# A short second sequence runs as a 17th tile of the mixer, mask constants are built in an earlier stage, and its cross-attention is done with the plain weights

## The diff under test

- memory_pass works for the prompt alone: the second kvT, qk and vo go, and the loads of the caches. The wqT fills come first, w_q is loaded in 8 blocks of 512 KB with a semaphore each, w_v has buffers of its own, and w_o goes into the buffers of w_k when those are read. VectorE's norm of the memory stands after its 4th emptied fill.
- MixerConstants: masks, vectors, eps and the sample's input states are made and loaded during memory_pass (GpSimd behind the identity, SyncE behind the loads of w_v).
- The mixer runs once, with 17 tiles. Tile 16 is the sample, padded to 128 tokens: its loads bring 32 columns, and `pads` on GpSimd fills the rest with 0 or 1 (7 memsets, after body 14 and after y_rwkv and wkv1 of tile 14). SyncE's sample_in waits for `padded`. Tiles 14, 15 and 16 are written out; tile 15 now has a next tile. States of prompt and sample are separate buffers; both are turned and stored at the end (10 stores, after `turned_out` reaches 4).
- w_out is loaded in the mixer, after sample_rest, in 16 blocks of 512 KB, one by one.
- y_rwkv0 is split: heads 0 to 3 behind `kv0`, heads 4 and 5 behind `rhs1`, heads 6 and 7 behind `sa1`; `sa` has a buffer for each chunk.
- attend_pass for the sample loads w_q, w_o and the cached keys and values (10 MB in all), turns the keys, and computes q, scores, read and product with w_o directly.

```diff
-mixer_pass(nc, "mixp", TP, P, 64, pc, 0, h_ends, ...)
-            mixer_pass(nc, "mixs", TS, TS, TS, pc, TP, ..., ahead, ahead_in)
-            attend_pass(nc, "atts", TS, TS, yt[1], ..., weights, ahead_in, None)
+        constants = MixerConstants(nc, ctx, a, 64, sample_in)
+        memory_pass(..., mem_k, mem_v, qk, vo, over, constants)
+        ahead = [(w_out[:, k, :], a["w_out"][0, k * P:(k + 1) * P, :]) for k in range(YT)]
+        mixer_pass(nc, "mixp", TP, TS, P, 64, ..., constants, (prompt_out, sample_out), ahead, ahead_in, w_at)
+    attend_pass(nc, TS, yt[1], ..., w_out, w_at, ahead_in, 16 * YT, a["mem_w_q"], a["mem_w_o"], a["cache_mem_k"], a["cache_mem_v"])
 # memory_pass
-        fills = [("memT", m) for m in range(MT)]
+        fills = [("wqT", k) for k in range(KT)]
+        fills += [("memT", m) for m in range(MT)]
         fills += [("kv", (a, m)) for a in range(2) for m in range(MT)]
-        fills += [("wqT", k) for k in range(KT)]
-        for g in range(2):
-            fills += [("kvT", (g, a, m)) for a in range(2) for m in range(MT)]
-            fills += [("qk", (g, k)) for k in range(KT)]
-            fills += [("vo", (g, k)) for k in range(KT)]
+        fills += [("kvT", (a, m)) for a in range(2) for m in range(MT)]
+        fills += [("qk", k) for k in range(KT)]
+        fills += [("vo", k) for k in range(KT)]
+            mixer_constants.load(sync)
+            sync.wait_ge(filled, at[("kv", (0, MT - 1))] + 1)
+            sync.dma_start(wo[:, :, :], rows_of(w_o)).then_inc(wo_in, 16)
 # mixer_pass, SyncE
+            i = PROMPT - NB
+            at_tile(i)
+            sync.wait_ge(padded, 7)
+            sample_in()
+            store(i, i % NB)
+            sync.wait_ge(stored, 16 * (i + 1))
+            sample_rest()
+            one_by_one(ahead, ahead_in, 0)
+            i = PROMPT - 1
+            store(i, i % NB)
+            sync.wait_ge(turned_out, 4)
 # mixer_pass, TensorE, chunk k
+                    if k:
+                        outputs_rwkv(k - 1, range(4, 6))
                     pe.wait_ge(*v_s.at(f"rhs{k}_{rows[-1].start}"))
                     ...
                     last.then_inc(*pe_s.did(f"sa{k}"))
+                    if k:
+                        outputs_rwkv(k - 1, range(6, HEADS)).then_inc(*pe_s.did(f"y_rwkv{k - 1}"))
                     ...
                     last.then_inc(*pe_s.did(f"kv{k}"))
+                    if k < NCH - 1:
+                        outputs_rwkv(k, range(0, 4))
 # attend_pass, TensorE
+            pe.wait_ge(w_out_in, w_out_count)
+            pe.wait_ge(yt_loaded, 16)
+            product(yt_in, w_out, YT).then_inc(mixed, 1)
+            for m in range(MT):
+                for c in range(KT):
+                    last = pe.transpose(..., keys[:, m, c * P:(c + 1) * P], ident[:, :])
+                last.then_inc(keys_turned, 1)
+            pe.wait_ge(hx_made, 1)
+            turn(2, hx).then_inc(hx_turned, 1)
+            for c in range(KT):
+                for k in range(KT):
+                    last = pe.matmul(ps[:, 2, c * T:(c + 1) * T], wq[:, k, c * P:(c + 1) * P], hxT[:, k, :], ...)
+            for h in range(MEM_HEADS):
+                for d in range(2):
+                    last = pe.matmul(ps[0:T, 4 + h // 2, ...], qT[:, 2 * h + d, :], keysT[:, 2 * h + d, :], ...)
+            turn(6, e).then_inc(probs_turned, 1)
+            for c in range(KT):
+                for m in range(MT):
+                    last = pe.matmul(ps[:, 3, c * T:(c + 1) * T], values[:, m, c * P:(c + 1) * P], pT[:, MT * (c // 2) + m, :], ...)
+            product(oT, wo, KT).then_inc(attended, 1)
 # attend_pass, VectorE: first
+            for m in range(MT):
+                vec.wait_ge(keys_turned, m + 1)
+                vec.tensor_copy(keysT[:, :, m * P:(m + 1) * P], ...).then_inc(keysT_made, 1)
             vec.wait_ge(gains_in, 32)
```

More of the change, by code:

```diff
@@ L1634, in _ @@
             load_in(0, 0, 0)
-            for dst, src in weights[:len(weights) // 2]:
-                sync.dma_start(dst, src).then_inc(weights_in, 16)
             load(0, 0, 0)
-            if state_in is not None:
-                for dst, src in state_views(state_in):
-                    sync.dma_start(dst, src).then_inc(states_in, 16)
-            for dst, src in ahead:
-                sync.dma_start(dst, src).then_inc(ahead_in, 16)
-            if TILES > 1:
-                load_in(1, 1, 0)
-                load(1, 1, 0)
-                with sync.Fori(0, TILES // NB - 1) as n:
-                    for j in range(NB):
-                        tile(n, j, True)
@@ L1649, in _ @@
-            for j in range(NB):
-                tile(TILES // NB - 1, j, False)
-            sync.wait_ge(stored, 16 * TILES)
-            sync.wait_ge(turned_out, 2)
-            out = [(src, dst) for dst, src in state_views(state_out)]
+            load_in(1, 1, 0)
+            load(1, 1, 0)
+            with sync.Fori(0, PROMPT // NB - 1) as n:
+                for j in range(NB):
+                    tile(n, j)
+            i = PROMPT - NB
+            at_tile(i)
+            sync.wait_ge(padded, 7)
@@ L1655, in _ @@
+            out = []
+            for s, state, turned in zip(states_out, states, turns):
+                out += [(dst, src) for src, dst in state_views(s, state[2], turned)]
             for dst, src in out:
@@ L1727, in _ @@
             g_f.start(pool)
-            each_tile(pool, front, body)
+            each_tile(pool, front, body, pads)
         @block.scalar
         def _(act):
-            for dst, src in weights[len(weights) // 2:]:
-                act.dma_start(dst, src).then_inc(weights_in, 16)
-            act.wait_ge(weights_in, 16 * len(weights))
+            act.wait_ge(constants.made, 1)
             load_ln_and_exp(nc, act)
@@ L1781, in front, with body @@
                 front_norm_exp()
-            def body(j, n, more):
+            def body(j, n, more, now, coming):
                 def level(m):
@@ L2410, in _, with memory_pass @@
             each_tile(vec, front, body)
-            vec.wait_ge(turn_pe, 2 if state_in is not None else 1)
-            for k in range(2):
-                vec.tensor_copy(turn[:, k, :, :].rearrange("p q v -> p (q v)"), ps[:, k, 0:4 * HEAD]).then_inc(turned_out, 1)
-def memory_pass(nc, mem_prompt, mem_g, w_k, w_v, w_q, w_o, g_pre_x, cache_k, cache_v, mem_k, mem_v, qk, vo, over):
+            for n, turned in enumerate(turns):
+                vec.wait_ge(turn_pe, n + 2)
+                for k in range(2):
+                    vec.tensor_copy(turned[:, k, :, :].rearrange("p q v -> p (q v)"), ps[:, 2 * n + k, 0:4 * HEAD]).then_inc(turned_out, 1)
+def memory_pass(nc, mem_prompt, mem_g, w_k, w_v, w_q, w_o, g_pre_x, mem_k, mem_v, qk, vo, over, mixer_constants):
     MT = MEM_LEN // P
@@ L2632, in attend_pass @@
-        o = sb("o", [TT, D_MODEL])
-        small = sb("small", [TT, 8])
-        mx = sb("mx", [TT, 3, MEM_HEADS])
+            return ctx.enter_context(nc.semaphore(f"atts_{name}"))
+        ctx.enter_context(nc.allow_non_contiguous_dma(reason="a vector over channels, once"))
+        wq = sb("wq", [P, KT, D_MODEL])
+        wo = sb("wo", [P, KT, D_MODEL])
+        keys = sb("keys", [P, MT, D_MODEL])
+        values = sb("values", [P, MT, D_MODEL])
+        keysT = sb("keysT", [P, KT, MEM_LEN])
@@ new lines, in _ @@
+            last.then_inc(scored, 1)
+            pe.wait_ge(probs_made, 1)
+            turn(6, e).then_inc(probs_turned, 1)
+            pe.wait_ge(values_in, 16)
+            pe.wait_ge(pT_made, 1)
+            for c in range(KT):
+                for m in range(MT):
+                    last = pe.matmul(ps[:, 3, c * T:(c + 1) * T], values[:, m, c * P:(c + 1) * P], pT[:, MT * (c // 2) + m, :],
+                                     start=m == 0, stop=m == MT - 1)
+            last.then_inc(read, 1)
```

702 lines of the change are left out of this document (325 added, 377 removed), and 2 rows, old and new, of the table STEPS.

## The computation

```python
p = rms_norm(x, g_pre) @ w_in                     # 1024 -> 6536 columns, split in 11
ya = rg_lru(conv(xa)) * silu(ga)                  # branch a
yb = rwkv7(pb, wkv state) * silu(gb)              # branch b: S = S*w + sa(x)kk*a + v(x)k
yc = rms_norm((ssd_scan(xbc, dt) + d*xs) * silu(z))  # branch c, chunks
yd = rms_norm(hgrn2(qd, fd, id)) * silu(gd)       # branch d, chunks
y = concat(ya, yb, yc, yd) @ w_out
x = x + rms_norm(y, g_post)
hx = rms_norm(x, g_pre_x)
q = hx @ w_q; o = softmax(q k^T / 16) v           # 4 heads of 256, memory of 256 tokens
x = x + rms_norm(o @ w_o, g_post_x)
```

## Baseline

| | us |
|---|---|
| median of 3 runs | 3552.79 |
| profiled execution, its own time | 3551.45 |
| its span, first to last instruction | 3549.7 |
| project_pass | 1331.3 |
| memory_pass to the first instruction of mixp | 221.1 |
| mixp to its first product | 25.3 |
| mixp from there to y_rwkv of tile 15 | 958.9 |
| stores of the prompt's states | 9.3 |
| mixs, one tile of 32 tokens, with its start and its stores | 116.5 |
| atts | 92.7 |
| out_pass and cross_pass | 794.6 |

### Its profile

One profiled execution on the slowest core, in us unless ns is written; L12 is line 12 of the kernel. 1 busy time (PEld: TensorE's weight loads), 2 busy tenths in 40 slices (PEclk: granted clock), 3 DMA queues, 4 the chain that ended last, 5 costly groups with the idle time before them and its releaser, 6 DMA issues. The chain is left out here.

```text
span 3549.7 us, 72166 instructions
## 1 busy us (share of the span) xinstructions
PE 3155.1 (89%) x30544; PEld 2728.8 (77%) x30544; DVE 1651.0 (47%) x2533; ACT 927.2 (26%) x1784; POOL 330.3 (9%) x402
## 2 busy tenths in 40 slices
PE   5999999999999997958888888888467899969998
PEld 5999999999999994637777777777451688858886
DVE  7675555565244441425556555655220433244443
ACT  3475444432122210002222222222110211121111
POOL 5000000000000000122122212221200000000000
PEclk9999999999999998979999999999758899979999
DMA  4111332222552226333242323232150333332221
GB/s 112 34 42 44 102 108 85 89 84 75 65 96 96 96 84 225 143 122 87 71 106 68 102 65 100 74 102 64 34 203 17 114 123 123 109 142 72 71 68 44
DMA packets 401268, 325.23 MB, mean 92 GB/s; under 512 B 92560, under 2 KB 367248, under 8 KB 399984
## 3 DMA queue, kind: packets, MB, share of 16 engines
q1 hardware_dynamic: 374272, 304.16, 29.1%
q0 software_dynamic: 4608, 16.78, 1.2%
q10 hardware_dynamic: 22128, 0.35, 0.4%
HBM read 192.77 MB, written 128.48 MB: 90 GB/s over the span
## 5 line engine op out<-in xcount | busy, mean ns | idle before, releaser
L1116 PE MATMUL in_ps<-in_hT_high,in_w_high 128*128 128x420 f32 x2080 | 752.1, 362 | 8.3 <-POOL in_hT_low L501 8.3
L1116 PE MATMUL in_ps<-in_hT_high,in_w_low 128*128 128x420 f32 x2080 | 735.6, 354 | 0.0
L1116 PE MATMUL in_ps<-in_hT_low,in_w_high 128*128 128x420 f32 x2080 | 735.5, 354 | 0.0
L1116 PEld LDWEIGHTS in_ps<-in_hT_high,in_w_high 128*128 128x128 f32 x2080 | 392.5, 189 | 33.7 <-issue 22.1
L1116 PEld LDWEIGHTS in_ps<-in_hT_low,in_w_high 128*128 128x128 f32 x2080 | 391.9, 188 | 13.0 <-issue 6.4
L1116 PEld LDWEIGHTS in_ps<-in_hT_high,in_w_low 128*128 128x128 f32 x2080 | 392.2, 189 | 7.3
L3007 PE MATMUL mixo_ps<-mixo_w_high,mixo_y_high 128*128 128x512 f32 x512 | 158.8, 391 | 17.7 <-DVE mixo_w_low L2983 17.7
L3007 PE MATMUL mixo_ps<-mixo_w_low,mixo_y_high 128*128 128x512 f32 x512 | 158.5, 391 | 0.0
L3007 PE MATMUL mixo_ps<-mixo_w_high,mixo_y_low 128*128 128x512 f32 x512 | 158.4, 391 | 0.0
L2175 DVE TENSOR_TENSOR mixp_qi<-mixp_ps,mixp_eye 128x256 f32<-128x256 f32 x160 | 65.5, 422 | 194.9 <-PE mixp_ps L1844 192.8
L94 ACT ACT_TABLE_LOAD x52 | 66.7, 1283 | 321.0 <-DMA mixp_gains<-in_ssd_norm_g_dram 235.6
(11 more groups left out here) (592 smaller groups left out, 5945.1 us busy)
## 6 DMA issues: line engine op xcount, KB each, us to landing
pc<-in_outs SPq DMA_DIRECT2D x270, 208.0 KB, 2.0
in_w_tile<-in_w_in_dram SPq DMA_DIRECT2D x52, 512.0 KB, 4.0
mixp_rw_in<-pc SPq DMA_DIRECT2D x16, 1024.0 KB, 6.2
mixo_y_in<-yt SPq DMA_DIRECT2D x16, 1024.0 KB, 6.1
mixp_gate_io<-pc SPq DMA_DIRECT2D x48, 256.0 KB, 2.8
mixp_hg_in<-pc SPq DMA_DIRECT2D x16, 768.0 KB, 4.9
yt<-mixp_gate_io SPq DMA_DIRECT2D x16, 768.0 KB, 4.6
pc<-in_full SPq DMA_DIRECT2D x8, 1040.0 KB, 6.2
```

Source lines behind the costliest of these rows:

```text
L1116: last = pe.matmul(o, left(a, k), right(b, k), start=p is passes[0], stop=p is passes[-1])
```

## On the chip

Run time went down by 3.4%.

The changed kernel takes 3434.37 us (median of 4 runs, 3430.62 to 3438.23), beside 3554.2 us of the kernel before (4 runs, 3548.97 to 3558.67): a ratio of 0.9663, 95% interval 0.9645 to 0.9682. The forecast was 3446, in a range of 3420 to 3468, and faster with a chance of 0.97. The gain was forecast as 105.6 us and is 119.8. The measured time lies 12 us under the forecast, within the whole range and outside the likeliest one of 3437 to 3455. Terms that are off stand against each other in it, so the stages are what to look at.

What follows compares the result with a forecast made beforehand. Passes stand strictly behind one another, touched stretches nearly TensorE work or waiting for a start; -74.0 - 6.4 - 2.0 - 47.4 + 24.2 = -105.6 from 3551.45 gives 3446, likeliest 3437 to 3455, whole range 3420 to 3468.

Steps and rivals of the forecast that it cites:

- Rival 1: In atts, narrow products for q, scores or values get full clock: 10 to 21 us less, say 3429; chance 0.25.
- Memory pass, -74.0: In memory_pass, second round, wait for w_v and wqT leave the path, against a later start: 74.0 us less.
- Inside are: Parts of memory_pass's saving: second round -61.4, w_v wait -7.95, half clock -1.9, wqT -7.15, later start +6.5.
- Rival 3: In memory_pass, transposes in blocks behind loads do not raise the clock: +1.9 twice, kvT +3.6, about 3453; chance 0.07.
- Start, -6.4: Mixer start: with vectors and masks done earlier and xbc at 3.5 us less, 18.9 us instead of 25.3.
- Interleaving: In the mixer, y_rwkv0's products moved into gaps before sa1 and kv1: 2 us less; bounds 12 saved to 2 lost.
- The 17th tile, -47.4: Sample as last mixer tile: period 60.6, late data 2.7, end +5.8, minus mixs 116.5: 47.4 us less.
- Rival 2: Load chains longer than medians (xbc, sample_in, w_out): together +12 to +14 us, 3459; chance 0.13.
- atts, +24.2: In atts, q, scores and values computed with plain weights for the sample: 24.2 us more in sum.
- (b): In atts, q = hx @ w_q as 64 narrow products, 128 records at half clock: 28.2 us.
- (e): In atts, the values: 32 records at 0.22, 7.0 us, and a copy of 0.5.
- (d): In atts, scores: 16 records of 256 columns at half clock, 6.9 us, for 16.19 before.

Runs made afterwards that it cites:

- memory_first: Changed kernel with the two memT fills ahead of the eight wqT, and VectorE's norm of the memory first: 3437.11 us, ratio 0.9689.
- changed_again: The changed kernel run once more, unaltered, as control: 3438.9 us, ratio 0.9678.
- pads_early: Changed kernel with GpSimd's seven memsets of the sample ahead of its levels for tile 15: 3433.97 us, ratio 0.9679.
- wide_q: Changed kernel with q of the sample computed with hx as the weight and w_q moving, then turned: 3430.56 us, ratio 0.9668.
- shifted changed kernel: Changed kernel with 32 unread products on TensorE ahead of the mixer's loop: 3438.26 us, ratio 0.9675.
- the three edits: Changed kernel with memT ahead of wqT, the sample's memsets early, and q with hx as the weight: 3421.31 us, ratio 0.9636.

## Review

### Why the prediction was right, and where its terms were off

The direction and the savings came as forecast. The closeness of the total is in part luck: the stages missed by +1.4, +5.1, +1.4, -26.9, -2.4 and +6.3 us, and the largest of these is in nothing that the change aims at. The result is also 5 us from Rival 1's 3429, whose mechanism did not come: q ran at half clock.

**Memory pass, -74.0 against -68.9.** The mechanism and nearly all of the sum are right (the parts listed behind "Inside are" make 71.9; the rest is that the first round before took more than the 61.4 of the second). The step that failed is "wqT needs 7.15 us and memT 3.65, and both fit under these loads". They fit on TensorE, but VectorE empties every fill: eight copies of 1.2 us, two norms and two memT stand in a row from 1343.42 until 1357.54, behind the first block of w_q. memory_first shows that the load would have come only 1 us earlier, 23.7 us behind the first load and not 21.3. So "387 GB/s" from the first load on was too quick as well: DMA moves 260 and 298 GB/s in the 4 us from 1334 and from 1338, and 410 only behind that, so 7.2 MB are moved 21.1 us behind the first load (341 GB/s in the mean), and then come 2 us of landing. That w_k's other half and w_v, issued right behind, take a part of the bandwidth is likely and was not tried. The rest of the 5 us is the lower clock at the two restarts (56.78 for 55.4, 29.55 for 27.87), less 1.3 at the stage's end.

**The clock after transposes.** TensorE's clock rose here too while only transposes ran: PEclk 0.50 from 1344 to 1347 and 0.96 in the stretch 1347 to 1350, with 29 of them in 3.00 us. By the rule of the Trainium skill ("TensorE: Matmul & The Clock Gate", Part 4: PE-mode transpose) it would not have; the trace disagrees for these transposes, whose records are MATMULs of f32. So Rival 3's reason did not come, and kvT ran at full clock (3.68 us). Two of its three prices were paid all the same, as the clock fell around the waits for VectorE: the products with w_k start at PEclk 0.50 and those of qk at 0.63, which costs some 1.4 and 1.7 us.

**Start, -6.4 against -5.0.** xbc took 3.3 as forecast; the first load, dt_in, took 3.3 instead of 1.6. In changed_again the start is 18.4, a hair under the forecast 18.9.

**Interleaving, "0.12 us a tile, some 2 us in 17 tiles".** Mis-sized. "TensorE waits for wkv0 anyway" was the wrong reading: in the kernel before TensorE has no wait for wkv0 at all, while the changed kernel has one of 0.25 us in 16 tiles. The 24 products had been longer than VectorE's step, so half of them could go from the chain into the two gaps of 0.61 us, which is worth 1.0 us a tile in TensorE's waits. How much of it reaches the total is not settled. The changed kernel's medians give 9 us, within the stated bounds (12); the kernel before gives 3, and there its periods with a turn grew by 2.0. A difference in the periods without a turn (55.7 to 55.3, and 56.7 to 56.2) is no evidence: a single period of 60.6 makes the second, and kernels with the same order differ by as much.

**The 17th tile, -47.4.** From b_key of tile 14 to that of tile 15 it is 55.5 us, and from there to that of the sample 65.4, where 60.6 and 2.7 were forecast. 6.8 of it are the stall that was put at 2.7, just outside its bounds of 0 and 6. Of the 4.1 us too few, 2.2 are the load chain: 13.8 us to the last issue and 2.2 to the landing make 16, where I had 13.8 in all. The rest is that the product was due earlier: without a stall, in pads_early, it comes 8.4 us behind b_key and not 10.7. This much of Rival 2 came; xbc and w_out were in time. The gap between y's store and atts is 13.9 us, 15.1 forecast. pads_early shows the stall's cause and takes it away.

**What was missing from the sum: the tiles' periods.** The forecast took them as given, and named only a longer mixer as a sign of being wrong; it was shorter. Of the 27 us, some 22 are in the first 14 periods, which fell from 821.7 to 797.6 us in all where 2 were forecast. The six of them that hold a turn of the hardware loop cost 62.3 us before and 58.2 in the changed kernel, 24 us together. Another 5 are the period of tile 14, without a turn: 60.6 before and 55.5 now (57.4 to 59.1 in the three other unshifted kernels of that family, 54.3 to 56.2 in the changed one's). And part is the draw of two profiles: over the kernels whose mixer is the same, it takes 1082.8 to 1084.8 before and 1008.4, 1023.7, 1016.4 and 1015.0 in the changed kernel, changed_again, memory_first and wide_q, so the surplus is 12 to 27 us.

In a period with a turn TensorE is busy for 51.9 us before and 50.3 in the changed kernel, in the mean, at PEclk 0.92 to 0.94 and 0.94 to 1.00; so 1.6 of the 4 us are less busy time, at a higher clock, and 2.5 less idle time. The longest wait in such a period is for GpSimd's levels (about 4 us) in four of six before, with "issue" beside it; in the changed kernel it is "issue" in five of six, up to 3.6 us, and GpSimd's levels in one. "Issue" says that TensorE waited for nothing that the profile shows. That its own instructions come late there is the likely reading, and not shown.

Shown: unread instructions ahead of the loop shorten the mixer of the kernel before by 19 us, shift the periods with a turn by -1.0 and by about +1.5 us each, and change what ends the waits in them. Shown too: the split order does not shorten them in the kernel before (64.3 for 62.3). Not shown: that all 4 us are a matter of place. The shifted changed kernel stays at 60.2, below every kernel of the other family (61.3 to 64.3). What the rest is stays open; masks and tiles lie elsewhere in SBUF, and that was not tried alone.

**atts, +24.2 against +21.8.** Right by its steps: (b) 27.49 for 28.2, (e) 7.01 for 7.0, and half clock through (b), as Rival 1 would not have it. (d) was 5.83 for 6.9, as the clock rose within it (PEclk 0.72 from 2588 to 2591). The estimate from the Trainium skill ("TensorE: Matmul & The Clock Gate", LDWEIGHTS (loading the stationary operand)), 13.7 us, does not hold at this clock: PEld was busy for the same 14.00 us with 67 loads, 0.209 each.

**out_pass and cross_pass, "not touched, so I cost them at nothing": +6.3.** This step is wrong. Its inputs come "from the same buffers" only by name: w_out, and w_low which is made in its place, moved from byte 16512 to 163808, and what is allocated behind it moved as well. The three kernels with w_out at the bottom have 794.2 to 794.7 us, the eleven profiles with it at the top 800.6 to 804.1, in either family. Neither alignment nor w_high's place mends it; the place of y's buffers, which moved in all eleven, was not tried alone, and why the top is slower is open.

Rivals 4 and 5 did not happen: w_out's last load is issued 15 us before y is stored. The version with the three edits beats both kernels: 3421.31 us.

### What to carry to other kernels

Before a term is called hidden, follow every engine that works on it: the loads and TensorE had room for the transposes, VectorE had not, and behind VectorE stood the load at 1 us distance. A stage with unchanged instructions is not unchanged if its operands move in SBUF, and a hardware loop is not if code ahead of it moves; compare the stages of the profile, not only the total, and repeat one kernel before reading a few us out of a stage. A product with few rows on one side can be written either way round; look at the granted clock of each form, since here the gain of the wide form was the clock and not the count of records.

### What the runs showed of the hardware

- The same 1536 products of 128x128 with 512 columns took 391 ns each with w_out's place at byte 16512 of a partition, and 393 to 399 ns with it at 163776 or 163808: out_pass and cross_pass together take 6 to 10 us more.
- 128 unread instructions on TensorE ahead of a hardware loop made the kernel before 0.4% faster (ratio 0.996, 0.9947 to 0.9974). The changed kernel's mixer took 1008 and 1024 us in two profiles of the same program.
- TensorE stayed at PEclk 0.50 while it was busy for 14.00 of 14.00 us with 32-column products; it rose from 0.50 to 1.00 within a product of the same arithmetic in 512-column records, and with 128-column transposes alone. A narrow record takes 0.214 us at half clock (27.49 / 128).
- At the start of memory_pass DMA moved 260 and 298 GB/s in two stretches of 4 us with loads queued up, and 410 in the 14 us behind them.
